# Block masks of seven rotary heads applied to the probabilities on VectorE

### What is the reference?

```python
def moba_attention(q, k, v):      # q and k are roped, L = 256
    kmean = mean of k over each block of 256 keys
    gate = q . kmean, past blocks only
    top_idx = the 3 past blocks with the highest gate, for each query
    s_sel = q . k of those blocks * SCALE      # all other past blocks are left out
    s_own = q . k of the own block * SCALE, causal
    p = softmax(concat(s_sel, s_own))
    return p @ v
```

### Which lines change?

For the rotary heads at positions 3 to 6 and 12 to 14 the mask matmuls are gone. VectorE writes the turned mask as 16 rows of 16-bit words (all ones or zero); a DMA puts rows of it in DRAM, and nine DMAs per head bring groups of up to four rows back, each row copied to all 128 partitions, into two buffers. After the exponential VectorE takes the bitwise AND of P with the mask row, as 32-bit words; the running sum and the value matmul wait for it. The rotary head at position 15 keeps the matmuls, with a mask tile of its own. The rope sum moves from VectorE to GpSimd, and all value groups of rotary heads are copied out of PSUM by ScalarE, where before the last two of eight were. GpSimd casts a weight block in two halves, and the casts of the first three output-projection blocks stand in its list for the last head.

```diff
+def _nmask(i):
+    s, b = MAC[i]
+    return int(s > 0 and b != 4 * s)
+
+
+def _masked(p, i):
+    return MOBA[p] and p < NH - 1 and _nmask(i)
+
+
+MGROUP = [(1, 0, 4), (1, 5, 3), (2, 0, 4), (2, 4, 4), (2, 9, 3), (3, 0, 4), (3, 4, 4), (3, 8, 4), (3, 13, 3)]
+MASKS = [sum(_nmask(k) for k in range(i)) for i in range(NM + 1)]
+MLOAD = {0: [0, 1], 9: [2], 12: [3], 17: [4], 21: [5], 24: [6], 29: [7], 33: [8]}
+
+
+def _mgroup(i):
+    s, b = MAC[i]
+    return [(g, b - b0) for g, (gs, b0, c) in enumerate(MGROUP) if gs == s and b0 <= b < b0 + c][0]
+
+
+MLAST = [max(i for i in range(NM) if _nmask(i) and _mgroup(i)[0] == g) for g in range(9)]
...
-VBYACT = lambda p, idx: MOBA[p] and idx >= 6
+VBYACT = lambda p, idx: MOBA[p]
...
+    def sp_mask_out(p):
+        sp.wait_ge(s_mT, 3 * (MI[p] + 1))
+        if MI[p]:
+            sp.wait_ge(s_mk[0], 16 * 5 * MI[p])
+            sp.wait_ge(s_mk[1], 16 * 4 * MI[p])
+        sp.dma_start(out=mask_d[:].rearrange("s b n -> b s n"), in_=mb[1][0:16, 1:4, :]).then_inc(s_mkout, 16)
+
+    def sp_mask(p, g):
+        if g < 2:
+            sp.wait_ge(s_mkout, 16 * (MI[p] + 1))
+        if g < 2 and MI[p]:
+            sp.wait_ge(s_pm, MASKS[NM] * MI[p])
+        if g >= 2:
+            sp.wait_ge(s_pm, MASKS[NM] * MI[p] + MASKS[MLAST[g - 2] + 1])
+        s, b0, c = MGROUP[g]
+        src = mask_d[s - 1:s, b0:b0 + c, :].rearrange("a b n -> a (b n)").to_broadcast([128, c * SQ])
+        sp.dma_start(out=mb[g % 2][:, 0:c, :].rearrange("p a b -> p (a b)"), in_=src).then_inc(s_mk[g % 2], 16)
...
+                if k == 38 and MOBA[a] and a < NH - 1:
+                    sp_mask_out(a)
+                if MOBA[p]:
+                    for g in MLOAD.get(k, []):
+                        sp_mask(p, g)
...
+    def pool_half(u, h):
+
+        kind, a, b = u
+        if h == 0:
+            pool.wait_ge(s_stg, 16 * (STGNO[u] + 1))
+            if a == 2 and b == 2:
+                pool.wait_ge(s_unit, UDONE(0, 'K', 7))
+            else:
+                pool.wait_ge(s_unit, UDONE(a - 1, 'KQV'[b], (7, 3, 7)[b]))
+        ins = pool.tensor_copy(out=(wk, wq, wvv)[b][:].rearrange("p a b -> p (a b)")[:, 1024 * h:1024 * h + 1024], in_=stage[:, 1024 * h:1024 * h + 1024])
+        if h:
+            ins.then_inc(s_wc, 1)
...
-        pool.wait_ge(s_unit, STAGE1)
-        for i in range(2):
-            pool.memset(maskT[i][:], 0.0).then_inc(s_mem0, 1)
...
-        for p in range(NH - 1):
+        for p in range(NH):
             a = p + 1
             for k in range(NM):
-                for kind, i, half, pr in STEPS[a].get(k, []):
+                for kind, i, half, pr in STEPS[a].get(k - 1, []) if a < NH else []:
+                    if pr is not None and pr < 11:
+                        pool_ropesum(a, pr)
+                for kind, i, half, pr in STEPS[a].get(k, []) if a < NH else []:
+                    if pr == 11:
+                        pool_ropesum(a, 11)
                     if MOBA[a] and kind in 'KQ' and half:
                         pool_cos(a, ROPE.index((kind, i)))
+                if p == NH - 1 and k in (20, 26, 32):
+                    if k == 20:
+                        pool.wait_ge(s_unit, LASTU[15])
+                    pool_ws(('o', (k - 20) // 6, 0), flat(wob[(k - 20) // 6][:]))
                 if (NM * p + k) % 6 == 0 and (NM * p + k) // 6 < 12:
                     pool_table((NM * p + k) // 6)
                 if MEM_A <= p < MEM_A + 4 and k in (6, 22):
                     pool_cast(('m', 2 * (p - MEM_A) + (k == 22), 0))
                 if p == 0 and k in (2, 26, 32):
                     pool_cast(('w', 2, {2: 2, 26: 0, 32: 1}[k]))
-                if p and p + 2 < NH and k in (31, 34, 37):
-                    pool_cast(('w', p + 2, {31: 1, 34: 0, 37: 2}[k]))
-            if p == 10:
-                pool.wait_ge(s_unit, UDONE(MEM_A + 4, 'M', 7))
-                for i in range(2):
-                    pool.memset(maskT[i][:], 0.0).then_inc(s_mclr, 1)
+                if p and p + 2 < NH and k in (31, 32, 34, 35, 37, 38):
+                    pool_half(('w', p + 2, (1, 0, 2)[(k - 31) // 3]), (k - 31) % 3)
 
     def pool_after():
-        for c in range(3):
-            if c == 0:
-                pool.wait_ge(s_unit, LASTU[15])
-            pool_ws(('o', c, 0), flat(wob[c][:]))
...
-        masked = MOBA[p] and s and blk != 4 * s
+        masked = p == NH - 1 and _nmask(i)
         if n >= 2:
             pe.wait_ge(s_P, n - 1)
         if n == 0:
             else:
                 pe.wait_ge(s_kk, KDONE[(p, 'K', 7)])
                 pe.wait_ge(s_qq, QDONE[(p, 'Q', 3)])
-        if i == 4 and MOBA[p]:
+        if i == 4 and p == NH - 1:
             pe.wait_ge(s_mT, 3 * (MI[p] + 1))
         for t in range(2):
 
             c0 = 130 if blk == 4 * s and t else 0
             ins = pe.matmul(ps[:, b + t, c0:SQ], lhsT=kT[p % 2][:, (2 * blk + t) * 128:(2 * blk + t) * 128 + 128], rhs=qT[p % 2][:, SQ * s + c0:SQ * (s + 1)], start=True, stop=not masked)
             if masked:
-                ins = pe.matmul(ps[:, b + t, 0:SQ], lhsT=identb[:, blk:blk + 1].to_broadcast([128, 128]), rhs=maskT[p % 2][:, SQ * s:SQ * (s + 1)], start=False, stop=True)
+                ins = pe.matmul(ps[:, b + t, 0:SQ], lhsT=identb[:, blk:blk + 1].to_broadcast([128, 128]), rhs=m15[:, SQ * s:SQ * (s + 1)], start=False, stop=True)
...
-                pe.wait_ge(s_V, VPL.index((p, 5 if MOBA[p] else 7)) + 1)
-        if _nfix(i):
+                else:
+                    pe.wait_ge(s_V, VPL.index((p, 7)) + 1)
+        if _masked(p, i):
+            pe.wait_ge(s_pm, MASKS[NM] * MI[p] + MASKS[i] + 1)
+        elif _nfix(i):
             pe.wait_ge(s_fix, FIXES[NM] * p + FIXES[i] + 1)
         else:
...
     def dve_rope(p, r):
         dve_rot(p, r)
-        dve_ropesum(p, r)
         dve_ksum(p, r)
 
     def dve_rot(p, r):
         kind, idx = ROPE[r]
         return kT[p % 2][:, 512 * idx:512 * idx + 512] if kind == 'K' else qT[p % 2][:, SQ * idx:SQ * (idx + 1)]
 
-    def dve_ropesum(p, r):
+    def pool_ropesum(p, r):
         R, n = RN(p, r), rope_n(r)
         c = cs[R % 2]
-        dve.wait_ge(s_cos, R + 1)
-        dve.wait_ge(s_rot, R + 1)
-        dve.tensor_tensor(out=rope_dst(p, r), in0=c[:, 0:n], in1=c[:, n:2 * n], op=ALU.add).then_inc(s_rope, 1)
+        pool.wait_ge(s_cos, R + 1)
+        pool.wait_ge(s_rot, R + 1)
+        pool.tensor_tensor(out=rope_dst(p, r), in0=c[:, 0:n], in1=c[:, n:2 * n], op=ALU.add).then_inc(s_rope, 1)
...
-        dve.tensor_scalar(out=maskv[:, :, 0:16], in0=gm[:], scalar1=-1.0, scalar2=-NEGM, op0=ALU.add, op1=ALU.mult).then_inc(s_maskv, 1)
+        dve.tensor_scalar(out=maskv[:, :, 0:16], in0=gm[:], scalar1=-1.0 if p < NH - 1 else -NEGM, scalar2=0.0 if p < NH - 1 else NEGM, op0=ALU.mult, op1=ALU.add).then_inc(s_maskv, 1)
 
     def dve_maskT(p, idx):
         i = UNO[(p, 'T', idx)]
-        m = maskT[p % 2]
+        m = mb[1][:].rearrange("p a b -> p (a b)") if p < NH - 1 else m15
         dve.wait_ge(s_unit, i + 1)
-        if p == ROPE1:
-            dve.wait_ge(s_mem0, 2)
-        if p == 12:
-            dve.wait_ge(s_mclr, 2)
+        if p == NH - 1 and idx == 0:
+            for r in range(32, 128, 32):
+                dve.memset(m15[r:r + 32, :], 0.0)
+        if MI[p]:
+            dve.wait_ge(s_pm, MASKS[NM] * (MI[p] - 1) + MASKS[MLAST[7] + 1])
...
+    def dve_mask(n):
+
+        p, i = n // NM, n % NM
+        if not _masked(p, i):
+            return
+        g, row = _mgroup(i)
+        if _nfix(i):
+            dve.wait_ge(s_fix, FIXES[NM] * p + FIXES[i] + 1)
+        else:
+            dve.wait_ge(s_P, n + 1)
+        dve.wait_ge(s_mk[g % 2], 16 * ((5, 4)[g % 2] * MI[p] + g // 2 + 1))
+        m = mb[g % 2][:, row:row + 1, :]
+        P = Pb[n % 3][:].bitcast(I32)
+        dve.tensor_tensor(out=P, in0=P, in1=m.bitcast(I32).to_broadcast([128, 2, SQ // 2]), op=ALU.bitwise_and).then_inc(s_pm, 1)
+
     def dve_dadd(n):
 
         P = Pb[n % 3]
         i = n % NM
-        if _nfix(i):
+        if _masked(n // NM, i):
+            dve.wait_ge(s_pm, MASKS[NM] * MI[n // NM] + MASKS[i] + 1)
+        elif _nfix(i):
             dve.wait_ge(s_fix, FIXES[NM] * (n // NM) + FIXES[i] + 1)
...
+                dve_mask(n)
                 dve_dadd(n)
...
-                    for r in range(11):
-                        if MOBA[a] and rope_at[r] + 1 == k:
-                            dve_ropesum(a, r)
```

More of the change, by code:

```diff
@@ L8 @@
 BF16 = mybir.dt.bfloat16
+I16 = mybir.dt.int16
+I32 = mybir.dt.int32
 AF = mybir.ActivationFunctionType
@@ L225, in build_program @@
     mixT_d = nc.dram_tensor("mixT_d", [NH, 128, NQ], BF16, kind="Internal").ap()
+    mask_d = nc.dram_tensor("mask_d", [3, 16, SQ], I16, kind="Internal").ap()
     rk_d = nc.dram_tensor("rk_d", [1, 4096], F32, kind="Internal").ap()
@@ L243, in build_program @@
     s_rowm, s_rowc = sem("rstd_turned"), sem("rstd_row")
+    s_mk = [sem("mask_in%d" % i) for i in range(2)]
     s_kk, s_qq = sem("plain_k"), sem("plain_q")
```

(11 more changed lines are left out.)

### What did one profiled run look like?

The page is one execution under the profiler, slowest core; times in us unless marked ns, Lnnn a source line. Parts: engine busy times, 40 slices in busy tenths (PEclk is TensorE's granted clock), DMA queues, the critical chain, the costliest instruction groups (busy, mean ns, idle before and its releaser), DMA issues.

```text
span 2714.6 us, 63466 instructions; the slowest of 8 cores (2696.9 to 2714.6 us)
## 1 busy us (share of the span) xinstructions
PE 2587.9 (95%) x23150; PEld 1922.2 (71%) x23300; DVE 1474.1 (54%) x2532; ACT 1190.7 (44%) x2050; POOL 575.7 (21%) x369
## 2 busy tenths in 40 slices
PE   6998999999999999999999899899999999999996
PEld 4656777777777777777777566588888888844442
DVE  4766566666555455566665612566777776710004
ACT  4656553443445555553443444544444444421111
POOL 1022121121011001121121175811111111123223
PEclk9999999999999999999999999999999999999998
DMA  9844222322222111222321754265344344355453
GB/s 296 278 139 145 88 95 83 105 87 90 79 83 71 60 53 67 98 93 84 105 87 57 246 192 169 79 192 198 141 156 155 141 147 149 137 191 189 164 201 143
DMA packets 91968, 361.83 MB, mean 133 GB/s; under 512 B 10864, under 2 KB 28304, under 8 KB 69136
## 3 DMA queue, kind: packets, MB, share of 16 engines
q1 hardware_dynamic: 91664, 357.76, 38.9%
HBM read 331.65 MB, written 26.07 MB: 132 GB/s over the span
## 4 chain that ended last, share of the span: by engine, by line
PE 90%; DVE 3%; ACT 2%; DMA 2%; issue 2%; SPq 1%; POOL 0%; ACTq 0%; DVEq 0%; POOLq 0%
PE ps L1186 23%; PE ps L819 20%; PE ps L828 15%; PE ps L1202 10%; PE ps L966 5%; PE ps L993 5%; PE ps L1113 4%; PE ps L968 2%; PE ps L1000 1%; PE ps L842 1%; PE ps L1211 1%; PE ps L1075 1%; PE ps L1093 1%; DVE sb_h L1808 1%; DMA sb_xp<-xr 1%
## 5 line engine op out<-in xcount | busy, mean ns | idle before, releaser
L1593 DVE TENSOR_TENSOR sb_dacc<-sb_P,sb_dacc 128x516 f32<-128x516 bf16 x576 | 437.8, 760 | 230.4 <-ACT sb_P L1283 152.2
L828 PE MATMUL ps<-sb_wv,sb_x 128*128 128x128 bf16 x7168 | 445.8, 219 | 4.5 <-ACT sb_VV L1250 4.4
L819 PE MATMUL ps<-sb_x,sb_wk 128*128 128x512 bf16 x1809 | 441.6, 381 | 8.5 <-DVE sb_VV L1633 1.7
L828 PEld LDWEIGHTS ps<-sb_wv,sb_x 128*128 128x128 bf16 x7168 | 422.2, 98 | 18.3 <-issue 6.4
L819 PEld LDWEIGHTS ps<-sb_x,sb_wk 128*128 128x128 bf16 x1920 | 186.3, 98 | 177.1 <-issue 5.8
L1441 ACT ACTIVATE sb_y<-sb_t,sb_convb,sb_convw 128x512 f32<-128x512 f32 x176 | 143.3, 814 | 360.6 <-DVE sb_t L1777 360.4
L966 PE MATMUL ps<-sb_q,sb_kT 128*128 128x258 bf16 (+1 forms) x1280 | 270.4, 270 | 19.9 <-ACT sb_P L1283 13.2
L1202 PE MATMUL ps<-sb_aT,sb_wd 128*128 128x512 bf16 x1207 | 264.6, 379 | 1.3
L1282 ACT ACTIVATE sb_P<-ps,sb_fb,sb_rS 128x258 bf16<-128x258 f32 x320 | 181.1, 566 | 184.9 <-PE ps L966 146.4
L1276 ACT ACTIVATE sb_P<-ps 128x516 bf16<-128x516 f32 x264 | 157.9, 599 | 233.3 <-PE ps L968 213.5
L993 PE MATMUL ps<-sb_P,sb_VV 128*128 128x258 bf16 (+1 forms) x1280 | 243.4, 272 | 7.9 <-DVE sb_P L1561 5.1
(11 more groups left out here) (190 smaller groups left out, 3653.3 us busy)
## 6 DMA issues: line engine op xcount, KB each, us to landing
sb_ws<-wup SPq DMA_DIRECT2D x88, 1024.0 KB, 5.1
sb_stage<-wh SPq DMA_DIRECT2D x48, 1024.0 KB, 6.0
sb_ws<-wdn SPq DMA_DIRECT2D x64, 704.0 KB, 6.8
sb_xp<-xr SPq DMA_DIRECT2D x64, 512.0 KB, 10.0
sb_cs<-csk_d SPq DMA_DIRECT2D x64, 512.0 KB, 3.4
sb_ws<-wo SPq DMA_DIRECT2D x16, 1024.0 KB, 6.6
sb_cs<-csq_d SPq DMA_DIRECT2D x32, 258.0 KB, 3.1
sb_hT<-xh SPq DMA_DIRECT2D x4, 2064.0 KB, 32.9
```

Source lines behind the costliest of these rows:

```text
L819: ins = pe.matmul(ps[:, BANK[i], 0:n], lhsT=w[:, kc, :], rhs=src[:, kc, c0:c0 + n], start=(kc == 0), stop=(kc == KC - 1))
L828: ins = pe.matmul(ps[:, BANK[i], 128 * t:128 * t + 128], lhsT=src[:, kc, c0:c0 + 128], rhs=wvv[:, kc, :], start=(kc == 0), stop=(kc == KC ...
L1593: dve.tensor_tensor(out=dacc[:], in0=P[:], in1=dacc[:], op=ALU.add).then_inc(s_da, 1)
```

### How fast was the old version?

| quantity | value |
|---|---|
| median of 3 runs | 2735.88 us (2714.04 to 3032.07) |
| the profiled execution | 2715.62 us, span of its slowest core 2714.6 us |
| TensorE busy | 2587.9 us, 95% of the span |
| VectorE busy | 1474.1 us, 54% |
| ScalarE busy | 1190.7 us, 44% |
| GpSimd busy | 575.7 us, 21% |
| chain that ended last | 90% TensorE, 3% VectorE, 2% ScalarE, 2% DMA |
| mask matmuls (line 968) | 528, from 409 to 1537 us |

### What did the forecast say?

TensorE was taken to bound the rotary heads. From 2715 us, 51 for mask matmuls came off, 12 for values on ScalarE and 5 for late masks and VectorE waits were added: 2681 us, range 2658 to 2730.

### What happened to the run time?

Change in run time: -0.41%.

The kernel became slightly faster: the ratio to the kernel before is 0.9959, 95% interval [0.9947, 0.9971]. The medians were 2707.45 us after and 2727.74 us before, over 18 runs each; the medians hold some disturbed executions, so the ratio, which leaves them out, is the figure to use. The spans of the profiled executions, 2714.6 and 2704.0 us, differ by 10.6 us.

A forecast was written before the change was run, and what follows sets the result against it.

The forecast's parts named there:

- the 5 us for late masks and waits for VectorE: In masked heads: mask loads coming late, and value matmuls waiting for VectorE's AND, together add 5 us.
- TensorE sets the pace of the rotary heads: In 1350 to 1400 us TensorE is busy 49.29 of 50 us at full clock; VectorE 31.09.
- 462 mask matmuls at 0.11 us each give 51 us: Seven rotary heads lose 33 masked blocks of two matmuls each, 0.11 us of issue apiece, all on the path: 51 us saved.
- Six more value groups per head on ScalarE cost 12 us: Value copies in rotary heads: 48 more groups on ScalarE each make TensorE wait 0.25 us, giving back 12 us.
- VectorE's load hardly moves and GpSimd has room: Per rotary head VectorE gains some 14 us of ANDs and loses some 12; GpSimd has room for passes up to 1.17 us.
- The strongest way to a slower kernel: In all 231 masked steps, ANDs queue behind rope work and 0.42 us shows before the value matmul: 97 us back, 2761 us.

### Why was the prediction wrong?

The kernel was forecast to become 34 us faster, 2681 us. It became about 11 us faster (ratio 0.9959 [0.9947, 0.9971], spans 2714.6 and 2704.0 us). The step that failed is the 5 us for late masks and waits for VectorE; TensorE's idle time grew by 22 us, and behind the waits its clock fell, which the sum did not have.

- **TensorE sets the pace of the rotary heads, and 462 mask matmuls at 0.11 us each give 51 us.** Right where there is other TensorE work in the step: slots 1 and 2 of a masked head fell by 4.5 us together (some 0.7 of it a shift of the mark between slots), with 36 mask matmuls (4.0 us) gone. Wrong in the last steps of a head. The window that it was read from, 1350 to 1400 us of the kernel before, ends ahead of them: they stand at 1402 to 1407 us there, and in 1400 to 1405 us TensorE was busy for 4.20 of 5 us even with its mask matmuls. Without these TensorE is not the limit there: slot 3 should have fallen by 3.3 us and grew by 0.8.
- **Late masks and waits for VectorE cost 5 us.** This is the step that failed, and the 5 us had no row behind it. TensorE's value matmuls waited 25.1 us for the AND, in only 23 waits, all at the seven boundaries between heads. The main cause of the small gain is that the ANDs of a head's last four steps are on the critical path: with those 28 of 231 ANDs left out the kernel took 2679.9 us (ratio 0.9875), and with 28 left out in the middle of slot 3 it took 2704.8 us (0.9965), no different from the change. No AND waited for a mask row. Waits for VectorE's sum over a key block, which itself waited for the rope sum on GpSimd, came to another 5.2 us.
- **The clock was not reckoned at all.** Windows of the masked stretches, kernel before and then kernel after:

```profile
400.00:770.00 370.00, 362.86 (x3734) 281.17 (x3767) 222.54 (x460) 145.01 (x293) 58.71 (x48) 1.00 0.27 88
1210.00:1500.00 290.00, 282.32 (x2925) 218.52 (x2947) 179.87 (x374) 113.92 (x240) 49.73 (x43) 1.00 0.26 84
```

```profile
400.00:770.00 370.00, 351.27 (x3583) 263.99 (x3581) 271.31 (x537) 162.18 (x365) 107.58 (x96) 0.97 0.40 118
1210.00:1500.00 290.00, 271.47 (x2747) 203.04 (x2746) 217.83 (x430) 132.16 (x313) 96.51 (x86) 0.96 0.36 102
```

  The granted clock fell from 1.00 to 0.97 and 0.96, which is 0.03 x 370 + 0.04 x 290 = 23 us of full-clock time at most, since part of it coincides with waits. Counted in slices of 1 us, and only as far as TensorE was busy in them, it is 17.5 us. Its idle time in these windows grew from 14.8 to 37.3 us. So 51 saved, less 22.4 of idle time and 17.5 of clock, leaves 11 us, as measured. The wait for weights at 405 us, which only this core has, is in both losses, and smaller gains elsewhere are in neither, so the match is closer than the account deserves. With the ANDs of the last four steps left out the idle time was 30.9 us and the clock's share, counted in the same way, 5.9 us: more came back through the clock than through the waits. After 5 us with TensorE busy for 1.16 us the clock was 0.50 for the next 5. With score matmuls repeated at the boundaries, 25 us of extra work, the clock was 1.00 and 0.99 in the two stretches and the kernel took 2695.0 us, no more than without them. The section "HAM oscillation — how this bites in real kernels" of the Trainium skill's page "TensorE: Matmul & The Clock Gate" describes this pattern for a kernel that waits for DMA: the wait between two bursts of matmuls throttles the array, and the next burst starts at the lower rate. The trace agrees, here with waits for VectorE: eight projection matmuls took 3.62 us behind the wait and 1.94 us a little later.
- **Six more value groups per head on ScalarE cost 12 us.** Wrong by far. The 0.25 us per group came from one wait of 0.49 us near the end of each head, and it does not grow with the groups. TensorE's waits for ScalarE's value copies in 400 to 1500 us were 7.5 us in the kernel before (3.7 ahead of the value projection, 3.8 ahead of the turning of the mask) and 3.0 us in the kernel after, where another wait stands just ahead and can hide them. With the rope sums back on VectorE, and all values still on ScalarE, they were 9.0 us. So the six more groups cost 1.5 us at most. The rope sums, values and half casts without any AND gave a ratio of 1.0001 [0.9988, 1.0013].
- **VectorE's load hardly moves and GpSimd has room.** The sum of durations was about right (an AND has a median of 420 ns, as its row of equal width said), the reading was not. A share of busy time says nothing on what the engines do to each other. The rope sum takes 1.34 us on GpSimd and VectorE's running sum went from 748 to 818 ns; with the rope sums back on VectorE it was 745 ns again and the kernel took 2696.6 us, some 7 us less (ratio 0.9934 [0.9913, 0.9955], just overlapping the change's). The Trainium skill's page "SBUF — State Buffer", in "Who interferes with whom", says that a VectorE instruction with two SBUF inputs contends with a GpSimd instruction that reads SBUF. The trace agrees: a fix of two columns took 0.99 us and the AND behind it 1.08 us while GpSimd cast weights, and 0.15 and 0.43 us where that cast was cut.
- **The strongest way to a slower kernel: every one of 231 ANDs delays the value matmul, 97 us.** The order of VectorE's list was the right thing to fear, and its place was missed. It acted in 23 steps and not in 231, and what stood ahead of the AND was not rope work but the running sum, the choice of blocks and the next head's mask.

The last of the seven heads has a cost of its own. The timeline at its end, in the kernel after (line 1600 clears a mask tile, 1654 is the AND, 1055 the value matmul):

```profile
1483.57 0.92 DVE L1600 MEMSET sb_m<- 32x1032 bf16 x1 [0.27 <-issue]
1484.73 0.92 DVE L1600 MEMSET sb_m<- 32x1032 bf16 x1 [0.25 <-ACT sb_P L1334]
1485.91 0.92 DVE L1600 MEMSET sb_m<- 32x1032 bf16 x1 [0.25 <-issue]
...
1487.58 0.41 DVE L1654 TENSOR_TENSOR sb_P<-sb_P,sb_m 128x258 int32<-128x258 int32 x1
1488.13 0.59 PE L1055 MATMUL ps<-sb_P,sb_VV 128*128 128x258 bf16 x2 [4.57 <-DVE sb_P L1654]
```

VectorE clears the mask tile of the head at position 15 in front of an AND, and TensorE's longest wait, 4.57 us, is there. With the ANDs of the last four steps left out the clearing was still there, and so was a wait of 2.96 us. It was not tried alone.

What stays open: with the last ANDs left out the kernel is still some 16 us above 2714.6 - 51 = 2664 us, and its slot 0 is 10.2 us against 8.4 before (some 0.7 of it a shift of the mark). The waits left there are for the halo fix, for the clearing ahead of it and once for ScalarE; how the rest divides between GpSimd's passes, the choice of blocks and the clock was not measured.

### What carries over to other kernels?

When work is moved from the limiting engine to an idle one, count step by step and not by share: find the steps in which the limiting engine has no other work, and add up there what the receiving engine must do before the next instruction can go. Here 12% of the moved operations cost more than half of the missing gain, and the same number elsewhere cost nothing. Matmuls that look like waste can be what keeps TensorE's clock up; when they go from a stretch that then waits, price the lower clock behind it as well. A wait seen in one place of a schedule is no price for the same operation in another.

### What did the runs show of the hardware?

- Adding 25 us of TensorE work did not make the kernel slower (2695.0 us against 2707.5 us, ratios 0.9937 and 0.9959): some 11 us of it ran in waits, and the granted clock in the two stretches was 1.00 and 0.99 and not 0.97 and 0.96.
- Behind waits of 0.60, 1.37 and 2.43 us, with little work between them, the granted clock was 0.50 here for some 5 us.
- An operation on 128 x 2 elements took 0.99 us on VectorE beside a GpSimd cast, against 0.15 us without it.
- A bitwise AND on 258 words of 32 bits, with one operand repeated over two halves, took VectorE 420 ns in the median, as long as a float32 product of 258 elements with one operand in PSUM (422 ns).
